# The down stage of a transformer layer by token: gated features as weights, w_down moving

### What does this kernel compute?

```python
def conv_ffn(h, prefix, w_up, conv_w, conv_b, w_down):
    up = h @ w_up
    T = up.shape[1]
    ext = jnp.concatenate([prefix.astype(up.dtype), up], axis=1)
    c = conv_b + sum(ext[:, j:j + T] * conv_w[j] for j in range(CONV_WIDTH))
    gate, val = jnp.split(c, 2, axis=-1)
    return (jax.nn.gelu(gate) * val) @ w_down, ext[:, -(CONV_WIDTH - 1):]
...
    f, conv_state = conv_ffn(rms_norm(x, g_ffn_pre), conv_prefix, w_up, conv_w, conv_b, w_down)
    x = x + rms_norm(f, g_ffn_post)
```

### Which lines change?

The down product is turned round: the gated features of 128 tokens are TensorE's weights, and rows of w_down, 1024 columns in two halves of 512, move through them; the output has tokens on the partitions. For 21 of 22 tiles each operand is split into a rounded part and a remainder (type fp32r), and three products are added: high by high, low by high, high by low. One tile is multiplied in full precision. ScalarE makes the rounded parts, GpSimd and VectorE the remainders, GpSimd also does the gating. The sample's token is summed by VectorE, tile by tile, as w_down times a value per partition, and 8 small matmuls with ones add up its partitions. The residual of the 128 tokens is transposed by TensorE in the up stage. w_down now lies in panels of four row tiles; the first has a buffer of its own. The norm's sum is taken by ScalarE along the free axis.

```diff
+DN_ROWS = PANEL // D
+DN_PANELS = -(-FT // DN_ROWS)
+NPANEL = W_DN + DN_PANELS - 1
+DN_PLAIN = (21,)
+DN_LO_DVE = (7, 9, 11, 13, 15, 17, 19)
+DN_LO_POOL = tuple(f for f in range(FT) if f not in DN_PLAIN + DN_LO_DVE)
+DN_SPLIT = tuple(f for f in range(FT) if f not in DN_PLAIN)
+DN_LAST = 3
+NHI = 8
+EARLY_HI = {12: (0,), 13: (1,), 14: (2,), 15: (3,), 19: (4,), 20: (5,), 21: (6,)}
+EARLY_SUM = {12: (0,), 13: (1,), 14: (2,), 15: (3,), 18: (4,), 19: (5,), 20: (6,), 21: (7,)}
+EARLY_LO = {13: (0,), 14: (1,), 15: (2,), 16: (3,), 20: (4,), 21: (5,)}
+FIRST_DN_AT = W_UP + 6
+TURN_AT = 4
...
+                if p == FIRST_DN_AT:
+                    sp.wait_ge(x1t_ps, 1)
+                    sp.wait_ge(x1_made, 3)
+                    sp.wait_ge(subsq_made, 4 + KT)
+                    sp.dma_start(w_dn0[:, :, :].rearrange("p k n -> p (k n)"), w_dn[0]).then_inc(first_dn_in, 16)
+                    sp.dma_start(gain_row, norm_row.rearrange("(k n) -> k n", k=KT).partition_broadcast(P)).then_inc(gain_in, 16)
...
+            def low_gated(n):
+                pool.wait_ge(ghi_made, n + 1)
+                G.tensor_tensor(g_lo[:, n, 0:P], g_t[:, n, 0:P], g_hi[:, n, :].bitcast(F32), ALU.subtract).then_inc(glo_made, 1)
+            def low_weights(f):
+                pool.wait_ge(dhi_made, DN_SPLIT.index(f) + 1)
+                pool.wait_ge(smp_made, f + 1)
+                G.tensor_tensor(down_lo(f), down_weights(f), down_hi(f)[:, :].bitcast(F32), ALU.subtract).then_inc(dlo_pool, 1)
+            for n in range(FT):
+                pool.wait_ge(gelu_made, n + 1)
+                G.tensor_tensor(g_t[:, n, :], conv[n % 2][:, 0, :], conv[n % 2][:, 1, :], ALU.mult).then_inc(g_made, 1)
+                if n >= 1 and n - 1 in DN_SPLIT:
+                    low_gated(n - 1)
+                for f in EARLY_LO.get(n, ()):
+                    low_weights(f)
+            if FT - 1 in DN_SPLIT:
+                low_gated(FT - 1)
+            late = [f for f in DN_LO_POOL if f not in [e for n in EARLY_LO for e in EARLY_LO[n]]]
+            for f in late:
+                low_weights(f)
+                if f == late[0]:
+                    pool.wait_ge(tail_made, 1)
+                    pool.dma_start(conv_out, tails[:, :, :]).then_inc(conv_stored, 16)
...
+            def high_gated(n):
+                act.wait_ge(g_made, n + 1)
+                A(g_hi[:, n, :], g_t[:, n, 0:P], ACT.Copy).then_inc(ghi_made, 1)
+            def high_weights(f):
+                m = DN_SPLIT.index(f)
+                act.wait_ge(*down_in(f))
+                if m >= NHI:
+                    act.wait_ge(dn_ps, DN_SPLIT[m - NHI] + 1)
+                A(down_hi(f)[:, :], down_weights(f), ACT.Copy).then_inc(dhi_made, 1)
...
+                if n >= 2 and n - 2 in DN_SPLIT:
+                    high_gated(n - 2)
                 if n >= 1:
                     act.wait_ge(conv_2, 2 * n)
                     A(conv[(n - 1) % 2][:, 0, :], conv[(n - 1) % 2][:, 0, :], ACT.Gelu_apprx_tanh).then_inc(gelu_made, 1)
+                for f in EARLY_HI.get(n, ()):
+                    high_weights(f)
             act.wait_ge(conv_2, 2 * FT)
             A(conv[(FT - 1) % 2][:, 0, :], conv[(FT - 1) % 2][:, 0, :], ACT.Gelu_apprx_tanh).then_inc(gelu_made, 1)
+            for n in (FT - 2, FT - 1):
+                if n in DN_SPLIT:
+                    high_gated(n)
             act.preload_act_table_set("natural_log_exp_and_others")
             A(tails[:, :, :], up_x[:, :, UX - TAIL:UX], ACT.Copy).then_inc(tail_made, 1)
-            for d in range(KT):
-                act.wait_ge(dn_ps, d + 1)
-                A(sub_sq[:, d, HALO:], bank(d % 4)[:, 0:P + 1], ACT.Square).then_inc(subsq_made, 1)
-            rstd(2)
+            for f in DN_SPLIT:
+                if f not in [e for n in EARLY_HI for e in EARLY_HI[n]]:
+                    high_weights(f)
+            act.wait_ge(smp_ps, 1)
+            A(sq_smp[:, :], bank(4)[:, 0:KT], ACT.Square, accum_out=sum_smp[:, :]).then_inc(subsq_made, 1)
+            act.wait_ge(ss_ps, 3)
+            A(rs_smp[:, :], bank(5)[:, 0:1], ACT.Ln, bias=eps[:, :], scale=1.0 / D).then_inc(rln_made, 1)
+            act.wait_ge(rln_made, 3)
+            A(rs_smp[:, :], rs_smp[:, :], ACT.Exp, scale=-0.5).then_inc(rstd_made, 1)
+            for c in range(2):
+                act.wait_ge(dn_half, c + 1)
+                act.wait_ge(subsq_made, 4 + KT + 1 + c)
+                A(sq_tok[:, :], bank(DN_BANKS[c]), ACT.Square, accum_out=sum_tok[:, c:c + 1]).then_inc(subsq_made, 1)
+            act.wait_ge(subsq_made, 4 + KT + 3)
+            act.wait_ge(scaled, 5)
+            A(rs_out[:, 1:2], sum_tok[:, 1:2], ACT.Ln, bias=rs_out[:, 0:1], scale=1.0 / D).then_inc(rln_made, 1)
+            act.wait_ge(rln_made, 4)
+            A(rs_out[:, 1:2], rs_out[:, 1:2], ACT.Exp, scale=-0.5).then_inc(rstd_made, 1)
...
-            def gated(n):
-
-                dve.wait_ge(gelu_made, n + 1)
-                gate, value = conv[n % 2][:, 0, :], conv[n % 2][:, 1, :]
-                V.tensor_tensor(g_t[:, n, P:], gate[:, NQ - 1:], value[:, NQ - 1:], ALU.mult)
-                V.tensor_tensor(g_t[:, n, 0:P], gate[:, 0:P], value[:, 0:P], ALU.mult).then_inc(g_made, 1)
+            dve.wait_ge(x1_made, 2)
+            V.tensor_copy(x1_smp[:, :], trunk[:, :, NQ - 1]).then_inc(x1_made, 1)
+            def sample_down(f):
+                x1 = g_t[:, f, NQ - 1:NQ]
+                w = down_weights(f).rearrange("p (k n) -> p k n", k=KT)
+                dve.wait_ge(*down_in(f))
+                dve.wait_ge(g_made, f + 1)
+                if f == 0:
+                    t = V.tensor_scalar(smp_sum, w, x1, None, ALU.mult)
+                else:
+                    dve.wait_ge(smp_made, f)
+                    t = V.scalar_tensor_tensor(smp_sum, w, x1, smp_sum, ALU.mult, ALU.add)
+                t.then_inc(smp_made, 1)
+            def low_down(f):
+                dve.wait_ge(dhi_made, DN_SPLIT.index(f) + 1)
+                dve.wait_ge(smp_made, f + 1)
+                V.tensor_tensor(down_lo(f), down_weights(f), down_hi(f)[:, :].bitcast(F32), ALU.subtract).then_inc(dlo_dve, 1)
...
+                for f in EARLY_SUM.get(n, ()):
+                    sample_down(f)
+            for f in range(FT):
+                if f not in [e for n in EARLY_SUM for e in EARLY_SUM[n]]:
+                    sample_down(f)
+                if f - 1 in DN_LO_DVE:
+                    low_down(f - 1)
+            dve.wait_ge(subsq_made, 4 + KT + 1)
+            V.tensor_tensor(sq_smp[:, :], bank(4)[:, 0:KT], g_fpost, ALU.mult).then_inc(sub_made, 1)
             dve.wait_ge(rstd_made, 3)
-            dve.wait_ge(sub_made, 4 + KT)
-
-            for q in range(NSTORE):
-                t = slice(4 * q, 4 * q + 4)
-                scale(4 * q, 4, OUT_COLS)
-                dve.wait_ge(scaled, 4 + q + 1)
-                V.tensor_tensor(y_t[:, t, :], trunk[:, t, OUT_COLS], sub[:, t, OUT_COLS], ALU.add).then_inc(y_made, 1)
+            dve.wait_ge(sub_made, 5)
+            V.scalar_tensor_tensor(y_smp[:, :], sq_smp[:, :], rs_smp[:, 0:1], x1_smp[:, :], ALU.mult, ALU.add).then_inc(y_made, 1)
+            def part(c):
+                dve.wait_ge(subsq_made, 4 + KT + 2 + c)
+                V.tensor_tensor(half(y_part, c), bank(DN_BANKS[c]).rearrange("p (k n) -> p k n", n=P), half(gain_row, c), ALU.mult
+                                ).then_inc(sub_made, 1)
+            dve.wait_ge(gain_in, 16)
+            dve.wait_ge(subsq_made, 4 + KT + 2)
+            V.tensor_scalar(rs_out[:, 0:1], sum_tok[:, 0:1], 1.0 / D, EPS, ALU.mult, ALU.add).then_inc(scaled, 1)
+            for c in range(2):
+                part(c)
+            dve.wait_ge(rstd_made, 4)
+            dve.wait_ge(sub_made, 7)
+            for c in (1, 0):
+                V.scalar_tensor_tensor(half(y_tok, c), half(y_part, c), rs_out[:, 1:2],
+                                       bank(TURN_BANKS[c]).rearrange("p (k n) -> p k n", n=P), ALU.mult, ALU.add).then_inc(y_made, 1)
...
+                if n == TURN_AT:
+                    pe.wait_ge(x1_made, 2)
+                    pe.wait_ge(part_read, 2)
+                    for k in range(KT):
+                        c, kk = divmod(k, KT // 2)
+                        t = nc.tensor.transpose(bank(TURN_BANKS[c])[:, kk * P:(kk + 1) * P], trunk[:, k, HALO:HALO + P], ident[:, :])
+                    t.then_inc(x1t_ps, 1)
...
-            for d in range(KT):
-                use_panel(W_DN + d)
-                if d == 0:
-                    pe.wait_ge(rstd_made, 2)
-                if d >= 4:
-                    pe.wait_ge(sub_made, 4 + d - 3)
-                for f in range(FT):
-                    if d == 0:
-                        pe.wait_ge(g_made, f + 1)
-                    t = M(bank(d % 4)[:, 0:P + 1], panel(W_DN + d, FT)[:, f, :], g_t[:, f, :], start=(f == 0), stop=(f == FT - 1))
+            def down(f, c):
+                rows = slice(0, P)
+                out = bank(DN_BANKS[c])
```

(153 more changed lines are left out.)

4 lines of the change are left out of this document (1 added, 3 removed).

### What does the profiler show before the change?

How to read it: one execution, slowest core, us unless ns; L and a number is a source line. 1 busy time by engine, 2 the same in 40 slices (tenths; PEclk the granted TensorE clock), 3 DMA queues, 4 the chain that set the end, 5 groups by cost and what they waited for, 6 DMA issues and landing times.

```text
span 375.5 us, 6868 instructions; the slowest of 8 cores (373.2 to 375.5 us)
## 1 busy us (share of the span) xinstructions
PE 367.2 (98%) x2860; PEld 341.6 (91%) x2860; DVE 210.1 (56%) x473; ACT 127.5 (34%) x234; POOL 35.8 (10%) x68
## 2 busy tenths in 40 slices
PE   7999999999999999999999999999999999999993
PEld 7888888888799999989999999999999999999993
DVE  1896539930234688888888534263775555520003
ACT  3870131120214446566555620313443232330001
POOL 4333021000060000000000000013000000000000
PEclk9999999999999999999999999999999999999997
DMA  7999621291095997777857588996889886669801
GB/s 176 302 307 313 152 53 33 79 300 70 4 321 141 263 335 232 225 75 202 208 197 226 138 260 318 295 288 209 290 292 300 281 296 223 247 215 288 284 0 56
DMA packets 11870, 79.76 MB, mean 212 GB/s; under 512 B 2640, under 2 KB 3792, under 8 KB 7360
## 3 DMA queue, kind: packets, MB, share of 16 engines
q1 hardware_dynamic: 7632, 74.73, 62.5%
q10 hardware_dynamic: 3440, 2.58, 3.2%
q0 software_dynamic: 768, 2.02, 2.2%
HBM read 78.09 MB, written 1.24 MB: 211 GB/s over the span
## 4 chain that ended last, share of the span: by engine, by line
PE 96%; DMA 2%; DVE 1%; ACT 0%; issue 0%
PE ps L1074 26%; PE ps L1294 20%; PE ps L1000 12%; PE ps L1055 12%; PE ps L1310 10%; PE ps L1262 4%; PE ps L1140 3%; PE ps L1171 3%; PE ps L1161 2%; DMA x_raw<-x_keys 2%; PE ps L1268 1%; PE ps L1062 0%; PE ps L1212 0%; DVE y_t L976 0%; DVE sub L905 0%; PE ps L1041 0%
## 5 line engine op out<-in xcount | busy, mean ns | idle before, releaser
L1074 PE MATMUL ps<-h,ring 128*128 128x131 f32 (+2 forms) x640 | 79.6, 278 | 0.0
L1074 PEld LDWEIGHTS ps<-h,ring 128*128 128x128 f32 x640 | 75.2, 189 | 2.9 <-issue 2.3
L1294 PE MATMUL ps<-h,ring 128*128 128x131 f32 x672 | 75.9, 275 | 0.0
L1294 PEld LDWEIGHTS ps<-h,ring 128*128 128x128 f32 x672 | 75.8, 190 | 0.0
L1310 PE MATMUL ps<-g_t,ring 128*128 128x129 f32 x352 | 39.5, 274 | 0.0
L1310 PEld LDWEIGHTS ps<-g_t,ring 128*128 128x128 f32 x352 | 39.4, 191 | 0.0
L961 DVE SCALAR_TENSOR_TENSOR conv<-up_x,conv_p,conv 128x131 f32<-128x131 f32 x88 | 27.4, 353 | 13.8 <-ACT conv L609 13.0
L609 ACT ACTIVATE conv<-up_x,conv_p 128x131 f32<-128x131 f32 x44 | 19.5, 489 | 44.3 <-DVE up_x L951 44.3
L1055 PE MATMUL ps<-w_lo,x_hi 128*128 128x512 f32 x64 | 25.3, 396 | 0.0
L1055 PE MATMUL ps<-w_hi,x_hi 128*128 128x512 f32 x64 | 25.3, 395 | 0.0
L1055 PE MATMUL ps<-w_hi,x_lo 128*128 128x512 f32 x64 | 25.3, 395 | 0.0
(11 more groups left out here) (214 smaller groups left out, 534.4 us busy)
## 6 DMA issues: line engine op xcount, KB each, us to landing
ring<-w_in SPq DMA_DIRECT2D x11, 2048.0 KB, 13.8
ring<-w_up SPq DMA_DIRECT2D x11, 2048.0 KB, 10.8
ring<-w_dn SPq DMA_DIRECT2D x8, 1408.0 KB, 8.2
ring<-w_br SPq DMA_DIRECT2D x3, 2048.0 KB, 12.1
ring<-w_out SPq DMA_DIRECT2D x2, 2048.0 KB, 10.7
x_raw<-x_keys SPq DMA_DIRECT2D x7, 513.5 KB, 7.7
ring<-w_key SPq DMA_DIRECT2D x8, 256.0 KB, 8.1
x_str<-x_keys ACTq DMA_DIRECT2D x1, 524.0 KB, 6.3
```

Of the source, the lines that this page charges most:

```text
L1074: t = M(out, w[:, k, ct * P:(ct + 1) * P], x[:, k, cols], start=(k == 0), stop=(k == count - 1))
L1294: t = M(tiles(UP_BANKS[n % 4], 2, NQ)[:, i, :], panel(p, KT)[:, k, (2 * (n % 2) + i) * P:(2 * (n % 2) + i + 1) * P], h2[:, k, :], start=(k ...
```

### What were the times without the change?

| | before |
|---|---|
| time, median of 3 runs | 376.68 us (376.6 to 377.3) |
| span of the profiled execution (slowest core) | 375.5 us |
| TensorE matmul busy | 367.2 us (98%) |
| VectorE busy | 210.1 us (56%) |
| ScalarE busy | 127.5 us (34%) |
| GpSimd busy | 35.8 us (10%) |
| DMA, mean over the span | 212 GB/s |
| chain that ended last | PE 96%, DMA 2%, DVE 1% |

### What was predicted before the run?

VectorE was taken as the new bound, making the down stage 36 us instead of 39.5: 3.5 us saved, 1.8 lost to transposes, 1 gained in the tail, so 2.7 us less, 374.0 us, range 369.5 to 378.0.

### Faster or slower?

Slower: a run takes 7.1% more time than it did.

The changed kernel takes 403.6 us, median of 5 runs (403.42 to 404.23), against 376.67 us before: 1.0713 times as long, with a 95% interval of 1.0697 to 1.0728. In some executions the cores of one die ran at a lower granted clock and the kernel took 420 us or more; no time in this text is from such an execution. The profiled execution spans 402.4 us on its slowest core (375.5 before). TensorE's matmuls fill 93% of it (98% before), VectorE is busy 269.5 us (210.1), GpSimd 98.8 us (35.8), ScalarE 152.1 us (127.5).

A forecast was written before the change was run, and what follows sets the result against it.

The forecast's parts named there:

- keeps up with its share: Down stage: GpSimd, at 487 ns for 131 elements or more, was to keep pace with the work given to it.
- The other side: Strongest way to slower: GpSimd's subtractions stretch VectorE's sums to 1.5 us, remainders to 1.4; kernel 378 us; slower overall 0.22.
- The new bound is VectorE.: Down stage: VectorE's 14 sums and 7 remainders, 27.8 us after its lag, make the stage about 36 us, not 30.
- A sum of 1.35 us and a remainder of 1.27 us: VectorE: assumed length of each sum for the sample's token and of each weight remainder in the down stage.
- The lag of VectorE behind the up products: End of up stage: VectorE was to end its part about 5 us after the last up matmul.
- TensorE's rounded products of 512 columns: Down stage: six per row group in 21 of 22 groups, 0.217 us each, 27.4 us in all.
- The panels land in time.: Down stage: the loads of w_down were to arrive without delaying the work; no time was allowed for waits.
- The last stretch: End of down stage: the last half matmuls, 3.2 us, follow the sample's total, ready about 33 us into the stage.
- The transposes: Up stage: eight new ones on TensorE were to cost an estimated 1.8 us.
- The tail: From the last Square to the span's end, 6.8 us before: about 1 us less was expected.

### Why was the prediction wrong?

The prediction was 374.0 us, 2.7 us less than before, with a range of 369.5 to 378.0 us and a chance of 0.70 for faster. The kernel took 403.6 us.

**The main cause.** In this kernel a VectorE operation with two operands in SBUF and a GpSimd subtraction of two operands in SBUF did not run at the same time, and the change gave both engines long operations of this kind in the same stage. VectorE sums the sample's token (18 of these sums averaged 2353 ns), GpSimd subtracts rounded from exact rows (ten averaged 3224 ns, four earlier ones 2360 to 3340). With GpSimd's 14 row subtractions cut to one column, the kernel took 378.3 us instead of 403.6, and the same 18 sums averaged 1318 ns: 25.3 of the 27 us. With fills of full width in their place, which read nothing, it took 378.3 us too. With the subtractions moved to VectorE, at 1.24 us each, it took 392.05 us: the busier engine got more work and the kernel became faster by 11.5 us.

This is what the Trainium skill states, in "SBUF — State Buffer", section "🔬 SBUF: two separate sides": the two engines share a pair of ports under an exclusive lock held for the whole instruction, and a VectorE operation with two SBUF inputs contends for it only with a GpSimd operation that reads SBUF. The trace agrees: a sum started inside a subtraction took 3.41 us instead of 1.29, and one started inside a fill was not lengthened.

One operand is enough on GpSimd's side, and the kernel before shows it at its start, where GpSimd rounds weights (L402, one operand) beside VectorE's operations of two operands and 1026 elements (timeline: start us, length us):

```profile
13.09 1.22 DVE L643 TENSOR_TENSOR sq_sum<-sq_sum,x_sq 128x1026 f32<-128x1026 f32 x1
...
13.30 1.49 POOL L402 TENSOR_SCALAR w_hi<-ring 128x512 fp32r<-128x512 f32 x1 [1.89 <-DMA ring<-w_key]
...
14.23 1.64 DVE L635 SCALAR_TENSOR_TENSOR x_lo<-x_raw,x_hi 128x1026 fp32r<-128x1026 f32 x1
...
42.11 0.63 POOL L402 TENSOR_SCALAR w_hi<-ring 128x512 fp32r<-128x512 f32 x1 [4.98 <-PE ps L1000]
```

The rounding at 13.30 starts inside VectorE's operation and takes 1.49 us instead of 0.63; the VectorE operation at 14.23 starts inside that rounding and takes 1.64 us, where others of its kind take 1.27 to 1.29.

**Step by step.**

- *The step that failed: GpSimd "keeps up with its share".* The prediction judged GpSimd by its 131-element operations (487 ns) and counted its time as its own. Alone, a subtraction of 1024 columns takes 2.36 to 2.41 us, and that time comes off VectorE's. From VectorE's last tap (337.6 us) on there are 15 sums of 1.3 us, 7 subtractions on VectorE of 1.22 and 10 on GpSimd of 2.3: 19.5 + 8.5 + 23 = 51.0 us, if they run strictly one at a time. Measured: 48.8 us, to 386.4, so they run nearly so. The prediction counted only VectorE's operations, 14 sums and 7 subtractions in 27.8 us; without the first of the 15 sums, which it had put into the up stage, 47.3 us were measured for them. With GpSimd's subtractions cut to one column they took 26.9.
- *The other side was priced much too low.* The prediction did name GpSimd's subtractions slowing VectorE as its strongest way to slower, but as a sum of 1.5 us instead of 1.35, and 378 us. The mechanism is a wait for the whole of the other operation. The trace before had a sign: VectorE's seven remainders over 1026 elements averaged 1493 ns with GpSimd rounding weights in the same stretch, where the row of 512 elements took 752 and that of 131 took 353, which makes an estimated 1290 ns for 1026. That excess was averaged in, not asked about.
- *"The new bound is VectorE."* Right in kind even without GpSimd's subtractions: with them cut to one column, TensorE still sat idle for 5.8 of the 36 us up to the last sum, 0.7 us of it in each of the last three periods for a remainder of VectorE, and the kernel was no faster than before (378.3 against 377.6 us in the same comparison). A sum of 1.35 us and a remainder of 1.27 us were sized well: with GpSimd's subtractions cut they averaged 1.32 and 1.22. The lag of VectorE behind the up products was forecast at 5 us, and it was 9.1 us there (329.2 to 338.3, the eighth sum with it) and 9.9 in the changed kernel.
- *TensorE's rounded products of 512 columns* were put at 0.217 us each, by dividing 5.00 us by the 23 products of a window. That count holds products which only reach into the window; their starts lie 0.232 us apart in the trace of the kernel before, and 0.232 in the changed kernel too. So 126 of them need 29.3 us, not 27.4. VectorE was the bound, so this did not decide the time.
- *"The panels land in time."* Off by 4.3 us where VectorE is quick: with GpSimd's subtractions cut to one column VectorE waited that long for a panel of w_down ahead of its fifth sum. In the changed kernel VectorE had no idle time there.
- *The last stretch.* The prediction put 3.2 us of TensorE's work behind the last sum. It is 5.3 us at full clock, since the first half of the full-precision tile also came behind that sum, and the sample's products take 1.8 us, not 1. In the changed kernel it took 10.0 us, since TensorE ran at 1.2 GHz after its waits. With TensorE's gaps filled with dummy products that stretch took 5.3 us and the kernel 398.8 to 400.0 us, so 4 to 5 of the 27 us are clock, and they come only after the waits.
- *The transposes* cost 0.9 us, not the estimated 1.8, and the up stage's products ended at 329.2 us in both kernels. *The tail* is 5.5 us from the last product instead of 6.9, somewhat more than the 1 us forecast.

In sum: 403.6 to 378.3 us is GpSimd's subtractions and VectorE's operations holding each other up, with the clock loss that it brings; that the rest, 378.3 us where the prediction wanted 374, comes from VectorE's own load, the wait for a panel and the longer last stretch is read from the trace, and was not tested by runs of its own.

### What carries over to other kernels?

Before work is moved from VectorE to GpSimd, or added to both in one stage, add up the durations of VectorE's operations with two operands in SBUF and of GpSimd's operations that read SBUF, and hold that one sum against the stage (51.0 us by the sum here, 48.8 measured); if it binds, put the work on the engine that does it in less time. An engine's busy time in the profile holds its waits for such access: look for one kind of operation whose duration varies (347 to 2449 ns for one tap here) and see whether long ones end with the other engine's. And a stage in which TensorE waits in pieces can pay again after the last wait: with waits of up to 2 us in every period the last stretch ran at half clock, with waits of 0.7 us in the last three periods only it ran at full clock (1.00).

### What did the runs show of the hardware?

- One-column subtractions on GpSimd took 1.04 us when they began inside a VectorE subtraction, and 0.18 us when they met none: even the smallest waited until VectorE's had ended, and the profile shows the wait as busy time.
- A VectorE operation with one operand in PSUM and one in SBUF took its usual 0.42 us inside a GpSimd subtraction.
- ScalarE was not touched: its roundings of 1024 columns took 1.04 to 1.06 us, 17 of them in the stretch in which VectorE and GpSimd held each other up.
- A fill of 1024 columns on GpSimd takes 0.95 us, a subtraction of the same width 2.36 to 2.41 us; VectorE does that subtraction in 1.22 us.
- TensorE's granted clock was 0.50 in the 10 us after it had waited 6.5 us for a remainder, and fell to that level again twice in the part with gaps of up to 2 us per period. It stayed at 1.0 with the gaps filled by dummies.
- Eight full 128 x 128 transposes moved TensorE's next product back by 0.9 us, half of what eight products take at 0.22 us each (39.5 us for the 176 full-precision products of the down stage before).
